# One-tile steps at the end of the first pass, and the modulation's blocks added in two alternating halves

**Trace summary.** The page is one execution under the profiler, slowest core; times in us unless marked ns, Lnnn a source line. Parts: engine busy times, 40 slices in busy tenths (PEclk is TensorE's granted clock), DMA queues, the critical chain, the costliest instruction groups (busy, mean ns, idle before and its releaser), DMA issues.

```text
span 2146.7 us, 15919 instructions
## 1 busy us (share of the span) xinstructions
PE 1914.4 (89%) x5111; PEld 881.4 (41%) x5111; DVE 1176.5 (55%) x2072; ACT 389.9 (18%) x994; POOL 788.8 (37%) x711
## 2 busy tenths in 40 slices
PE   5999999999999799999999989998678688688687
PEld 3444454444444344554343434443233233233233
DVE  5788557725113387777344446346655655655644
ACT  3111021122311143444011111111101101101101
POOL 4322131100000365666334234237454454454443
PEclk9999999999999999999999999999889889789889
DMA  9999969966897999999999999999999999999997
GB/s 341 366 378 398 372 242 379 372 236 222 286 332 242 385 391 421 421 421 419 417 417 418 417 418 420 416 413 422 422 422 409 422 422 421 422 422 421 422 422 295
DMA packets 161616, 821.41 MB, mean 383 GB/s; under 512 B 17136, under 2 KB 23632, under 8 KB 86796
## 3 DMA queue, kind: packets, MB, share of 16 engines
q0 software_dynamic: 92160, 637.58, 72.5%
q1 hardware_dynamic: 67492, 182.12, 23.3%
q10 hardware_dynamic: 1896, 0.86, 0.1%
HBM read 818.37 MB, written 2.13 MB: 382 GB/s over the span
## 4 chain that ended last, share of the span: by engine, by line
PE 51%; DMA 35%; POOL 6%; issue 4%; DVE 3%; ACT 1%; SPq 0%; DVEq 0%; POOLq 0%; ACTq 0%
PE PS L1142 14%; PE PS L1640 13%; DMA arena<-in_peer_u_dram,idx_now 12%; DMA arena<-in_peer_v_dram,idx_now 9%; PE PS L1598 9%; POOL arena L640 5%; PE PS L1695 4%; DMA arena<-in_peer_w_q_dram 4%; DMA arena<-in_ada_w_dram 3%; DMA arena<-in_w_out_dram 3%; DMA arena<-in_w_branch_mla_dram 2%; PE PS L1204 2%; DMA arena<-in_w_branch_nsa_dram 2%; PE PS L1348 1%; PE PS L1566 1%
## 5 line engine op out<-in xcount | busy, mean ns | idle before, releaser
L1695 PE MATMUL PS<-arena 128*128 128x512 f32 x1008 | 486.8, 646 | 143.1 <-DMA arena<-in_peer_v_dram,idx_now 141.7
L640 POOL DMA_INDIRECT arena<-in_peer_v_dram,idx_now x256 | 366.7, 1433 | 577.1 <-PE PS L1640 319.9
L1640 PE MATMUL PS<-arena 128*128 128x512 f32 x1024 | 471.3, 605 | 23.4 <-DMA arena<-in_peer_v_dram,idx_now 20.3
L2277 DVE CUSTOM_DVE_ANT_0 arena<-arena 128x2048 f32<-128x2048 f32 x128 | 291.8, 2292 | 254.2 <-DMA arena<-in_peer_u_dram,idx_now 254.0
L2251 DVE CUSTOM_DVE_ANT_0 arena<-arena 128x2048 f32<-128x2048 f32 x128 | 292.3, 2290 | 173.4 <-DMA arena<-in_peer_u_dram,idx_now 170.5
L1695 PEld LDWEIGHTS PS<-arena 128*128 128x128 f32 x1008 | 207.4, 208 | 422.5 <-issue 389.6
L640 POOL DMA_INDIRECT arena<-in_peer_u_dram,idx_now x256 | 306.3, 1196 | 153.2 <-issue 70.4
L1598 PE MATMUL PS<-arena 128*128 128x512 f32 x688 | 318.1, 602 | 20.5 <-DMA arena<-in_peer_w_q_dram 9.7
L1142 PE MATMUL PS<-arena 128*128 128x512 f32 x720 | 319.4, 593 | 1.4 <-ACT arena L760 1.4
L1640 PEld LDWEIGHTS PS<-arena 128*128 128x128 f32 x1024 | 191.8, 193 | 256.1 <-issue 222.1
L1598 PEld LDWEIGHTS PS<-arena 128*128 128x128 f32 x688 | 126.0, 190 | 193.2 <-issue 138.6
(11 more groups left out here) (290 smaller groups left out, 1182.2 us busy)
## 6 DMA issues: line engine op xcount, KB each, us to landing
arena<-in_ada_w_dram POOLq DMA_DIRECT2D x64, 1024.0 KB, 8.1
arena<-in_w_in_dram SPq DMA_DIRECT2D x112, 512.0 KB, 8.1
arena<-in_ada_w_dram POOLq DMA_DIRECT2D x64, 512.0 KB, 11.5
arena<-in_w_out_dram SPq DMA_DIRECT2D x64, 512.0 KB, 10.0
arena<-in_peer_w_q_dram SPq DMA_DIRECT2D x64, 512.0 KB, 11.0
arena<-in_w_branch_nsa_dram SPq DMA_DIRECT2D x32, 512.0 KB, 11.5
arena<-in_w_branch_mla_dram SPq DMA_DIRECT2D x32, 512.0 KB, 10.6
arena<-in_x_dram SPq DMA_DIRECT2D x4, 1024.0 KB, 8.1
```

Source lines behind the costliest of these rows:

```text
L640: pool.indirect_dma_start(dst, None, tab, bass.IndirectOffsetOnAxis(ap=idx_now[:, now, e:e + 1], axis=0)).then_inc(landed, 16)
L1640: ins = nc.tensor.matmul(PS[:, k, :], diag[i % 8], Vrow0[i % RING0][:, k * NC:(k + 1) * NC], start=(i == 0), stop=False, skip_group_check= ...
L1695: ins = nc.tensor.matmul(PS[:, 4 + k, :], diag[e % 8], Vrow[e % RING][:, k * NC:(k + 1) * NC], start=(first and e == 0), stop=False, skip_ ...
L2277: v.tensor_tensor_reduce(row, row, h2[1], 1.0, 0.0, ALU.mult, ALU.add, dots[:, e:e + 1]).then_inc(u_free, 1)
```

**Timings so far.**

- time, median of 3 runs: 2149.46 us (2148.52 to 2150.75)
- the profiled execution's own time: 2148.85 us
- its span: 2146.7 us
- TensorE matmuls busy: 1914.4 us (89%)
- VectorE busy: 1176.5 us (55%)
- TensorE busy, 80 to 220 us, in stretches of 20 us: 20.00, 20.00, 20.00, 19.52, 20.00, 20.00, 20.00 us
- VectorE busy, the same stretches: 14.83, 17.41, 15.79, 16.72, 19.29, 13.40, 17.29 us
- DMA moved, the same stretches: 367, 368, 367, 393, 408, 376, 408 GB/s

**Reference program.**

```python
mod = jax.nn.silu(c) @ ada_w[l] + ada_b[l]              # (2048) @ (2048 x 12288)
sh_a, sc_a, g_a, sh_f, sc_f, g_f = [m[:, None, :] for m in jnp.split(mod, 6, axis=-1)]
h = rms_norm(x, attn_pre_g[l]) * (1 + sc_a) + sh_a
...
proj = h @ w_in                                         # (256 x 2048) @ (2048 x 7984)
```

**Patch.** The last step of two row tiles becomes two steps of one. Banks 6 and 7 are still used for the tail columns in pairs of row tiles, so only a step that ends a pair has its tail copied and added. VectorE's instruction for one row of a step, over segments 0 and 1 together, becomes two, one for each segment; each waits for the instruction of its own segment one row earlier. In the two last steps a DMA tile holds eight rows of 128 columns per segment in place of four rows of 256.

```diff
--- before.py
+++ after.py
@@ -338,7 +338,9 @@
 
         MAIN = (2, 3, 4, 0, 1, 5)
         QTRS = D // NC
-        STEPS = tuple((k, 2) for k in range(0, KD, 2))
+        STEPS = tuple((k, 2) for k in range(0, KD - 2, 2)) + ((KD - 2, 1), (KD - 1, 1))
+        PAIR_ENDS = [(k0 + s) % 2 == 0 for k0, s in STEPS]
+        PARTS_BEFORE = [q + sum(PAIR_ENDS[:q]) for q in range(len(STEPS) + 1)]
         PARTS = 4
         MOD_BANK, ADA_NSA = (3, 5, 5, 0), 2 * KD - 8
         WIDE45, WIDE23, TAILS = range(3)
@@ -346,7 +348,9 @@
         for q, (k0, s) in enumerate(STEPS):
             early = s if q == len(STEPS) - 1 else s // 2
             FIRST += [(q, WIDE45, k0 + k) for k in range(s)] + [(q, WIDE23, k0 + k) for k in range(early)]
-            FIRST += [(q, TAILS, k0 + k) for k in range(0, s, 2)] + [(q, WIDE23, k0 + k) for k in range(early, s)]
+            if PAIR_ENDS[q]:
+                FIRST += [(q, TAILS, k0 + s - 2)]
+            FIRST += [(q, WIDE23, k0 + k) for k in range(early, s)]
         FIRST_TILES = len(FIRST)
 
         def first_done(q, kind):
@@ -777,7 +781,8 @@
                 if q == len(STEPS) - 1:
                     for n in range(3):
                         main_out(n, first_done(q, WIDE23))
-                part_copy(q, TAILS)
+                if PAIR_ENDS[q]:
+                    part_copy(q, TAILS)
             act.wait_ge(xn_ready, NT)
             act.dma_start(qg_row, mla_q_norm_g[0, :].partition_broadcast(P)).then_inc(rows_in, 16)
             act.dma_start(kvg_row, mla_kv_norm_g[0, :].partition_broadcast(P)).then_inc(rows_in, 16)
@@ -1176,7 +1181,7 @@
                 kq, s = STEPS[q]
                 pe.wait_ge(ada_used, 2 * (kq + s))
                 if q:
-                    pe.wait_ge(part_out, 2 * q)
+                    pe.wait_ge(part_out, PARTS_BEFORE[q])
                 for k in range(2 * s):
                     c0 = 2 * kq + k
                     ins = nc.tensor.matmul(PS[:, 6, c0:c0 + 1], first_acc(q)[:, k * P:(k + 1) * P], ones[:, 0:1],
@@ -1194,18 +1199,18 @@
                     tile_ready(m)
                     if kind == WIDE45:
                         pe.wait_ge(hT_ready, k0 + 1)
-                    if kind == TAILS and k0 == kq:
-                        pe.wait_ge(part_out, 2 * q + 1)
+                    if kind == TAILS:
+                        pe.wait_ge(part_out, PARTS_BEFORE[q] + 1)
                     for t in range(NT):
                         for i in range(2):
                             kk, cols = (k0 + i, TAIL) if kind == TAILS else (k0, NC)
-                            bank, k1, k2 = ((6, kq, kq + s) if kind == TAILS or kind == WIDE45 and i else
+                            bank, k1, k2 = ((6, k0, k0 + 2) if kind == TAILS else (6, kq, kq + s) if kind == WIDE45 and i else
                                             (4 if kind == WIDE45 else 2 * i, 0, KD))
                             ins = nc.tensor.matmul(PS[:, bank + t, 0:cols], hT[:, kk, t * P:(t + 1) * P],
                                                    wring[:, m % WSLOTS, i, 0:cols], start=(kk == k1), stop=(kk == k2 - 1))
                         if t == 1:
                             ins.then_inc(w_used, 1)
-                        elif ahead and s == 2:
+                        elif ahead and s <= 2:
                             modulation_sums(q + 1)
 
             pe.wait_ge(pj_out, 2)
@@ -1214,7 +1219,7 @@
             pe.wait_ge(kdup_ready, 8)
             pe.wait_ge(cmpcols_ready, 1)
             pe.wait_ge(pj_out, 3)
-            pe.wait_ge(part_out, 2 * len(STEPS))
+            pe.wait_ge(part_out, PARTS_BEFORE[len(STEPS)])
             for b in range(4):
                 for k in range(4):
                     g, t = 2 * (b % 2) + k // 2, k % 2
@@ -1747,8 +1752,10 @@
                                     ALU.mult, ALU.add).then_inc(hT_ready, 1)
 
             def add_part(q):
-                dve.wait_ge(part_out, 2 * q + 2)
-                link(v.tensor_tensor(proj[:, :, G0:GM0], proj[:, :, G0:GM0], partial[(q - 1) % PARTS], ALU.add))
+                dve.wait_ge(part_out, PARTS_BEFORE[q + 1])
+                width = NC + TAIL if PAIR_ENDS[q] else NC
+                sums_ = proj[:, :, G0:G0 + width]
+                link(v.tensor_tensor(sums_, sums_, partial[(q - 1) % PARTS][:, :, 0:width], ALU.add))
 
             for n, (q, j0, rows_) in enumerate(ADA_FIRST):
                 part, wid = first_acc(q), 2 * STEPS[q][1] * P
@@ -1757,17 +1764,22 @@
                     modulate(0)
                 dve.wait_ge(ada_in[n % ADA_SLOTS], 32 * (n // ADA_SLOTS + 1))
                 for k in range(rows_):
-                    j, w = j0 + k, ada_ring[:, n % ADA_SLOTS, k * wid:(k + 1) * wid]
-                    if j:
-                        if k == 0:
-                            dve.wait_ge(ada_used, n)
+                    j = j0 + k
+                    for seg in range(2):
+                        c0, half = k * wid + seg * wid // 2, part[:, seg * wid // 2:(seg + 1) * wid // 2]
+                        w = ada_ring[:, n % ADA_SLOTS, c0:c0 + wid // 2]
+                        if j:
+                            if k:
+                                dve.wait_ge(dve_done, ch.n - 1)
+                            elif seg == 0:
+                                ch.wait()
+                            else:
+                                dve.wait_ge(ada_used, n)
+                            ins = v.scalar_tensor_tensor(out=half, in0=w, scalar=csil[:, j:j + 1], in1=half,
+                                                         op0=ALU.mult, op1=ALU.add)
                         else:
-                            ch.wait()
-                        ins = v.scalar_tensor_tensor(out=part, in0=w, scalar=csil[:, j:j + 1], in1=part,
-                                                     op0=ALU.mult, op1=ALU.add)
-                    else:
-                        ins = v.tensor_scalar(part, w, csil[:, j:j + 1], None, ALU.mult)
-                    ch.did(ins) if k < rows_ - 1 else ins.then_inc(ada_used, 1)
+                            ins = v.tensor_scalar(half, w, csil[:, j:j + 1], None, ALU.mult)
+                        ch.did(ins) if k < rows_ - 1 or seg == 0 else ins.then_inc(ada_used, 1)
                     if q and j0 == 0 and k + 1 == rows_ahead:
                         modulate(q - 1)
                 if n == 0:
```

**Forecast.** VectorE, TensorE and the DMA engines were taken to run almost level where the change acts. +3.5 us stall and +1 us at the column sums, with about 1.5 us absorbed, gave +3 us: 2152.5 us, range 2147.5 to 2158.

**Effect.** Run time stayed within half a per cent, up by 0.33%.

| | before | after |
|---|---|---|
| median, 8 runs each | 2149.60 us | 2156.89 us |
| lowest to highest | 2147.52 to 2150.97 us | 2154.79 to 2158.20 us |
| span of the profiled execution | 2146.7 us | 2153.3 us |

The ratio is 1.0033 with a 95% interval of 1.0024 to 1.0041: the change makes the kernel slower by 7.3 us (5.2 to 8.8 us). The spans differ by 6.6 us.

What follows compares the result with a forecast made beforehand.

Steps and rivals of the forecast that it cites:

- Two other terms: Behind the first pass: +1 us more at the column sums, and about 1.5 us of later DMA wait absorbed.
- The faster case: Early steps: alternating halves overlap to 0.65 us a row, the stall shrinks to 1 us, about 2147 us; faster 0.12.
- the whole direct gain: First pass, before the last step: the split can remove only TensorE's 0.5 us wait for VectorE's blocks.
- a row of two halves of 256 elements: VectorE's early steps: two alternating halves cost 2 x (0.27 + 0.13) = 0.80 us, no change.
- a row of two halves of 128: VectorE's two last steps: 0.27 us a half, 0.53 us a row, 17 us for 32 rows against 12.5 before.
- The wait before the last sums: Step 8: VectorE needs about 11 us, TensorE has 6.7 us; stall some 4 us in place of 0.5, +3.5 us.
- The wait at the column sums: Behind the pass: VectorE's four rows end at 236 or so, not 227.2, just behind the sums needing them: +1 us.
- The later DMA wait: After the first pass: about 1.5 us of a later DMA wait absorbs part of the delay.
- The carrying to the end: Behind the pass: TensorE stays full, so the delay reaches the kernel's end, +3 us.

**Why the prediction was right or wrong.**

**The main cause.** The change costs 7.3 us. TensorE waits 3.9 us for VectorE before the sums of the last one-tile step, and then runs at a mean granted clock of 0.61 for 8 us, which loses 3.1 us more; the first pass ends 7.2 us late. Between the sums of the two one-tile steps VectorE has the modulation, fifteen rows of the last row tile and a partial to add, 10.8 us, while TensorE has only 7.1 us of matmuls for that time. With the one-tile steps alone the wait was 3.5 us and the kernel took 2155.3 us, against 2149.4 before and 2156.9 with the whole change; with the halves alone the wait was 0.2 us and it took 2150.9 us, no measured difference. With a wait of 3.9 us put into the kernel before, ahead of its own last sums, the clock behind it fell to 0.60 as well, but the kernel took only 3.9 us longer: TensorE had come to the wait 0.8 us sooner, and 1.7 us were made up at the compression's products behind the pass. So the wait and the clock are shown as the loss of the pass. That nearly all of it reaches the end is a second part of the cost, which the one-tile steps bring too and which is explained only in part (below).

**The direction and the size.** The prediction gave 2152.5 us, range 2147.5 to 2158, and the kernel took 2156.9. The range held, and the direction was right. The prediction gave 0.50 to "the same" and 0.38 to "slower" and drew no line between them: the measured 0.33% is small, but its interval (1.0024 to 1.0041) does not contain 1, so the kernel is slower. The sum was +3.5 us for the wait, +1 us at the column sums and 1.5 us taken up by a later DMA wait, +3 us in all. The traces show +3.9 us for the wait, +3.1 us of clock behind it, nothing at the column sums and 0.3 us taken up: +6.7 us behind the compression's products. The step that was missing is the clock. Two other terms missed by 1.0 and 1.2 us in opposite directions, so that they cancel is luck. The faster case, a row of two halves in 0.65 us and a kernel of 2147 us, did not come, as the row took 0.81 us; its 2.5 us of gain were also more than the 0.5 us that the prediction itself called the whole direct gain.

**What the split can remove.** The only wait for VectorE's blocks that it could take away was 0.5 us. It is gone, but the same sums start at 155.48 us, against 155.46 before: the kernel after has small waits in earlier steps (0.7, 0.3 and 1.0 us between 119 and 141 us) in its place. No gain is seen. One of this size would be hard to see, as TensorE came to these sums at 154.2 us in one execution and at 155.8 us in another of two kernels that have the same code up to there.

**What the halves cost.** Forecast 0.80 us for a row of two halves of 256 elements, measured 0.81 against 0.785 as one instruction; forecast 0.53 us for a row of two halves of 128, measured 0.54 (eight rows, sixteen halves, in 4.29 us). Splitting the row saves the wait for its predecessor and pays the fixed cost twice. The Trainium skill, page "VectorE: DVE Perf Modes", section on the TRN2 errata, says that instructions on SBUF data pay a fixed amount each, whatever their length; the trace agrees, with 0.22 us of it in this multiply-and-add (0.751 us for 512 elements, 2.350 for 2048).

**The wait before the last sums.** Forecast "some 4 us", from 11 us of VectorE's work against 6.7 us of TensorE's. Measured 3.92 us, from 10.8 and 7.1 us. This step of the argument held in mechanism and in size. The cause is in the order: VectorE did one row of the last step, stood for 4.4 us until the sums of the step before came, and had the other fifteen rows still to do. With seven more rows moved in front of that wait, the wait of TensorE was 0.25 us.

**The term that was left out.** The sum counted a wait as what it lasts. Behind it the clock falls: the 28 matmul records behind the last sums took 13.81 us, and 11.09 us with the wait taken away. The sums just ahead of them took 1.02 us, and 0.60 there. Together that is 3.1 us, which the prediction put at nothing: it had TensorE "full behind that", and a full TensorE at 0.61 of its clock still falls behind. The Trainium skill, page "TensorE: Matmul & The Clock Gate", Part 1, says that the engine's clock has two levels, 1.2 and 2.4 GHz, and goes by how busy the engine has been; the trace agrees, as a clock of 0.61 over 8 us is mostly the lower level. The kernel before already showed such a stretch, a mean of 0.91 between 60 and 80 us, around a wait of 2.4 us: 36 records took 16.21 us behind it, and 14.52 us at the full clock. So this could have been priced beforehand, at least as a range.

**The wait at the column sums, forecast at +1 us.** It did not come, and for a reason: TensorE was itself 7 us late and reached the sums at 238.3 us, 0.7 us after VectorE's four rows (forecast to end at 236 or so, measured 237.6). But the limit is there. With seven more of VectorE's rows done ahead of its wait in the pass, TensorE was on time and waited 4.0 us at this place, and the kernel still took 2154.1 us; with the partial moved behind the pass it waited 1.9 us in the pass and 2.5 us here, and took 2156.4. So the one-tile steps make two losses that overlap: one of the order inside the pass, and one of VectorE leaving the pass about 7 us later than before even in the better order, because the last sums now come nearer to the pass's end (163.6 us in that kernel, 156.5 before) and all that VectorE does next stands behind them. Another 1.9 us there are longer waits of VectorE for its `ada_w` rows (9.9 us against 8.0). Whoever takes away the first meets the second. With 7.8 us of additions put behind the pass of the kernel before, TensorE waited 2.9 us there.

**The later DMA wait, forecast to take up 1.5 us.** Before, the compression's products waited 1.2 us for weights; with the change they still wait 0.9. Only 0.3 us were taken up, though TensorE came there 7 us later. In the kernel before with the wait put in, all 1.2 us were, and the stretch from the products to the mark was 1.7 us shorter. The difference is in what the DMA engines did meanwhile. From 155 to 170 us they moved 403 GB/s there and 410 before, but 255 after the change, at a busy share of 0.70. The missing 2.3 MB are about 6 us at 400 GB/s (an estimate), nearly all of TensorE's lateness. GpSimd's transfers of `ada_w` then waited up to 8.8 us for VectorE to free a ring slot, against 6.1 before. But they waited up to 6.9 us with the wait put in as well, at 403 GB/s, so that this is the reason is a reading of the traces and not shown. Nor was another cost of the one-tile steps to the DMA engines: from 130 to 150 us, fully busy, they moved 324 GB/s after the change and 326 with the one-tile steps alone, against 372 before and with the halves alone. Their blocks of `ada_w` come in rows of 128 columns in place of 256.

**The carrying to the end.** Forecast as "TensorE stays full behind that, so the delay reaches the end". The mark behind the compression was 6.7 us late and the end 6.6 us by the spans. In all seven kernels the delay of that mark, in one execution, and the difference of the median times agree within 1 us.

**What to carry to other kernels.**

A pipeline step can be made shorter only if every engine's work for it gets shorter, and in the order in which the engines wait: here TensorE's share of a step was halved, while VectorE's rows for the next one stood behind a wait for the step before. Price a wait of TensorE by its length and by the clock behind it, and then ask which later wait takes it up: here 3.9 us of waiting delayed the pass by 7 us and the whole kernel by 7.3, while the same wait put alone into the kernel before cost 3.9 us. And when an engine has slack of only 4 us at the next place where it is waited for, work pushed out of one place comes back there: look for the second wait before the first is taken away.

**What the runs showed of the hardware.**

A wait of TensorE can cost more than it lasts, and how much more is not set by its length alone. Behind 3.9 us of waiting the 28 records took 13.81 us, behind 1.9 us 12.79 us, and behind 0.25 us 11.09 us. But early in the kernel before, two waits of nearly the same length, for VectorE's modulation, end differently; TensorE's timeline, with 36 records of the same kind behind each:

```profile
51.54 14.52 PE L1204 MATMUL PS<-arena 128*128 128x512 f32 x36 [2.11 <-DVE arena L1746]
...
71.10 16.21 PE L1204 MATMUL PS<-arena 128*128 128x512 f32 x36 [2.43 <-DVE arena L1746]
```

The first loses nothing, the second 1.7 us. Later waits show the same. A wait of 2.9 us at the column sums, made by delaying VectorE behind the pass, left the clock at 1.00. One of 2.5 us at that place, with the partial moved, was followed by sums and products that took 1.6 us longer, and so was one of 4.0 us, with the rows done ahead. The three waits of 3.5 to 3.9 us before the last sums of the pass lost about 3 us (2.8 with the one-tile steps alone, 3.1 in the other two). So a range has to be forecast: from nothing to 1.7 us on top for waits of 2 to 3 us, and from 1.6 to 3.1 us for those of 3.5 to 4 us. What decides within the range is not shown.
